# Half of the output projection's weights outside the slab ring, in buffers of the expert-row gathers, and the query slabs earlier in the ring

**Profiler page.** How to read it: one execution, slowest core, us unless ns; L and a number is a source line. 1 busy time by engine, 2 the same in 40 slices (tenths; PEclk the granted TensorE clock), 3 DMA queues, 4 the chain that set the end, 5 groups by cost and what they waited for, 6 DMA issues and landing times.

```text
span 1678.8 us, 19131 instructions
## 1 busy us (share of the span) xinstructions
PE 1358.5 (81%) x7116; PEld 778.7 (46%) x7116; DVE 781.9 (47%) x1894; ACT 449.6 (27%) x1221; POOL 320.0 (19%) x272
## 2 busy tenths in 40 slices
PE   5999999998787787869988866799986665766576
PEld 3467886696444444435545322386832221221122
DVE  2102773437787786878888886527320010010001
ACT  1111214312353343445444334215110000000000
POOL 0000000003344344443445454202000000000000
PEclk7999999999999999899999999899988888887887
DMA  9547336918999999999999999853579999999996
GB/s 391 229 194 290 132 115 268 410 55 340 422 411 422 422 418 422 414 411 369 398 421 421 421 418 421 327 183 118 213 300 429 426 430 428 428 429 427 430 429 268
DMA packets 60268, 583.46 MB, mean 348 GB/s; under 512 B 6688, under 2 KB 7072, under 8 KB 8096
## 3 DMA queue, kind: packets, MB, share of 16 engines
q1 hardware_dynamic: 21456, 304.56, 43.9%
q0 software_dynamic: 36864, 268.45, 38.8%
q10 hardware_dynamic: 1872, 9.45, 1.5%
HBM read 581.39 MB, written 1.05 MB: 347 GB/s over the span
## 4 chain that ended last, share of the span: by engine, by line
DMA 45%; PE 38%; DVE 10%; ACT 4%; issue 3%; POOL 1%; SPq 0%; DVEq 0%; ACTq 0%; PEldq 0%; POOLq 0%
PE ps L1024 35%; DMA big<-peer_uv,big 19%; DMA slab<-w_stream 14%; DMA big<-w_stream 11%; DVE big L2105 4%; PE ps L1270 1%; POOL big L617 1%; ACT big L868 1%; PE ps L1278 1%; ACT big L864 1%; DVE stat L1981 1%; DVE big L2116 1%; DVE big L2053 0%; PE ps L1181 0%; ACT big L860 0%
## 5 line engine op out<-in xcount | busy, mean ns | idle before, releaser
L1024 PE MATMUL ps<-big 128*128 128x512 f32 (+2 forms) x2074 | 629.8, 571 | 176.9 <-ACT big L868 122.4
L1024 PEld LDWEIGHTS ps<-big 128*128 128x128 f32 (+1 forms) x2074 | 261.6, 178 | 501.5 <-ACT big L868 217.6
L617 POOL DMA_INDIRECT big<-peer_uv,big x256 | 309.0, 1207 | 756.5 <-DVE big L2089 386.1
L2105 DVE CUSTOM_DVE_ANT_0 big<-big 128x1024 f32<-128x1024 f32 x256 | 311.0, 1226 | 130.3 <-DMA big<-peer_uv,big 126.6
L1024 PE MATMUL ps<-slab,big 128*32 128x512 f32 x768 | 115.0, 735 | 72.6 <-DMA slab<-w_stream 70.0
L1024 PE MATMUL ps<-hT,slab 128*128 128x128 f32 (+1 forms) x1152 | 169.1, 305 | 1.1 <-ACT hT L667 1.1
L1024 PEld LDWEIGHTS ps<-hT,slab 128*128 128x128 f32 x1152 | 157.4, 193 | 19.4 <-issue 10.4
L860 ACT ACTIVATE big<-big 128x1 f32<-128x1 f32 x256 | 51.5, 201 | 345.4 <-DVE big L2105 344.8
L2320 DVE TENSOR_TENSOR big<-big,ps 128x512 f32<-128x512 f32 x8 | 5.5, 688 | 216.2 <-PE ps L1024 216.2
L1024 PEld LDWEIGHTS ps<-slab,big 128*32 128x32 f32 x768 | 23.7, 121 | 153.6 <-DMA slab<-w_stream 106.4
L988 ACT ACTIVATE big<-ps,mod,gain 128x128 f32<-128x128 f32 x32 | 12.0, 456 | 309.1 <-PE ps L1024 309.1
(11 more groups left out here) (343 smaller groups left out, 1236.4 us busy)
## 6 DMA issues: line engine op xcount, KB each, us to landing
slab<-w_stream SPq DMA_DIRECT2D x95, 2048.0 KB, 15.4
big<-w_stream SPq DMA_DIRECT2D x37, 2048.0 KB, 32.1
scratch<-w_stream SPq DMA_DIRECT2D x12, 2048.0 KB, 32.5
big<-peer_uv,big POOLq DMA_INDIRECT x256
big<-w_stream ACTq DMA_DIRECT2D x1, 2048.0 KB, 13.8
big<-rpb ACTq DMA_DIRECT2D x1, 1536.0 KB, 6.4
cst<-consts ACTq DMA_DIRECT2D x1, 1312.0 KB, 16.5
xT<-x_t SPq DMA_DIRECT2D x1, 1024.0 KB, 6.6
```

The costliest lines, as they stand in the source:

```text
L617: nc.gpsimd.indirect_dma_start(out=uv[b], out_offset=None, in_=peer_uv, in_offset=bass.IndirectOffsetOnAxis(ap=idxu[:, s:s + 1], axis=0)). ...
L1024: ins = nc.tensor.matmul(*a, **kw)
L2105: V.tensor_tensor_reduce(out=u, in0=u, in1=xtok, scale=1.0, scalar=0.0, op0=ALU.mult, op1=ALU.add, accum_out=dots[:, s:s + 1]).then_inc(do ...
```

**Old kernel.**

| what | value |
|---|---|
| time, median of three runs | 1680.54 us (1679.93 to 1681.13) |
| time of the profiled execution | 1680.59 us |
| its span, first to last instruction | 1678.8 us |
| mean granted TensorE clock | 0.927 |
| PE / DVE / ACT / POOL busy | 81% / 47% / 27% / 19% |
| HBM read | 581.39 MB, 347 GB/s over the span |
| DMA issued by GpSimd (the gathers) | 268.45 MB, 38.8% of 16 engines' span |
| slab loads, SyncE's queue | 95 into `slab`, 37 into `big`, 12 into `scratch`, 2048.0 KB each |
| chain that ended last: largest shares | DMA 45%, PE 38%, DVE 10% |

**Computes.**

```python
# end of the token mixer: m from the mLSTM, a from attention, both 512 wide
y = (sigmoid(g_m) * (m @ w_branch_m) + sigmoid(g_a) * (a @ w_branch_a)) @ w_out
x = x + g1 * y
# PEER, on h = modulate(rms(x)), blocks of 128 tokens
q = (xb @ w_query).reshape(128, 8, 2, 128)
s = einsum('mhpd,hpnd->mhpn', q, sub_keys)
# top 16 of each half, top 16 of their sums: idx, and g = softmax(top)
act = gelu(einsum('mhkd,md->mhk', expert_u[idx], xb))
x = x + g2 * einsum('mhk,mhkd->md', g * act, expert_v[idx])
```

**Change tried.** The two w_out slabs get separate places. Columns 512 to 1023 (`S_OUT_HIGH`) stay in the ring; columns 0 to 511 (`S_OUT_LOW`) leave it and are loaded by ScalarE's queue into `out_low`, which covers positions 4 and 5 of the row buffers, once attention's last head is filled. The slab order gets shorter by one there, so each query slab takes the ring place of its predecessor. The order of the row buffers changes so that positions 4 and 5 are gathered into as the sixth and seventh; the gather of slot 5 waits until four w_out chains of tile 1 are done, and four of them, not three, run ahead of slot 0. The load of `bm` is issued one attention unit earlier, and the wait of the next `extra[0]` load is moved by two slots.

```diff
-ROW_AT = (4, 2, 3, 0, 5, 6, 1)
+ROW_AT = (6, 2, 3, 0, 1, 4, 5)
 S_BA = S_ADA2 + 2 * ADA_SLABS - ADA_MIXED
-S_OUT = S_BA + 1
-S_QUERY = S_OUT + 2
+S_OUT_HIGH = S_BA + 1
+S_QUERY = S_OUT_HIGH + 1
 S_BM = S_G2 + 1
-N_SLABS = S_BM + 1
+S_OUT_LOW = S_BM + 1
+N_SLABS = S_OUT_LOW + 1
-OUT_AT = (None, None, None, 1, 2, 8, 9, 10)
+OUT_AT = (None, None, None, None, 2, 8, 9, 10)
+        out_low = at(big, 8192, SLAB).rearrange("p (k n) -> p k n", k=KD)
...
             sp.wait_ge(dot_ready, SLOTS_P)
-            sp.wait_ge(slot_summed, summed_before(SLOTS_P - 5))
+            sp.wait_ge(slot_summed, summed_before(SLOTS_P - 3))
             sp.dma_start(extra[0], w_stream[S_G2]).then_inc(g2_loaded, 16)
...
                 if s == 1:
                     pool.wait_ge(branch_filled, 3)
-                if s == 6:
+                if s == 4:
                     pool.wait_ge(branch_filled, 5)
+                if s == 5:
+                    pool.wait_ge(y_filled, KD + 4)
...
-                    if blk == 0 and u == 12:
+                    if blk == 0 and u == 11:
                         act.dma_start(at(big, 4096, SLAB), w_stream[S_BM]).then_inc(bm_loaded, 16)
...
             attention(0)
+            act.wait_ge(head_filled, UNITS)
+            act.dma_start(at(big, 8192, SLAB), w_stream[S_OUT_LOW]).then_inc(out_low_loaded, 16)
...
             def out_chain(t, j, dst):
-                w = k_view(S_OUT + j // 4)
+                w = k_view(S_OUT_HIGH) if j >= 4 else out_low
...
             pe.wait_ge(merged_ready, 2)
+            pe.wait_ge(out_low_loaded, 16)
             for j in range(KD):
                 out_chain(0, j, bank(Y0_BANKS[j // 2], P, j % 2 * P))
...
                 out_chain(1, j, bank(6 + j // 4, P, j % 4 * P))
-                if j % 4 == 3:
+                if j == KD - 1:
                     slab_done()
```

More of the change, by code:

```diff
@@ L366, in two_block_kernel @@
         bm_loaded = sem("bm_loaded")
+        out_low_loaded = sem("out_low_loaded")
         cond_loaded = sem("cond_loaded")
@@ L2417 @@
     for s in range(2):
-        put(S_OUT + s, a["w_out"][0][:, s * 512:(s + 1) * 512])
+        put((S_OUT_LOW, S_OUT_HIGH)[s], a["w_out"][0][:, s * 512:(s + 1) * 512])
         put(S_OUT2 + s, a["w_out_2"][0][:, s * 512:(s + 1) * 512])
```

**Estimate beforehand.** The prediction took the gathers' stretch, 387 to 1077 us, to be bound by transfers at 417 GB/s. Its terms, 5.0 + 1.1 = 6.1 us, took 1680.5 to 1674.5 us, with a range of 1671 to 1679 us.

**Effect.** The kernel needs nearly the same time, 0.32% less.

The kernel after takes 1675.1 us (median of eight runs, 1673.1 to 1676.7), against 1680.84 us for the kernel before, measured beside it (eight runs, 1676.8 to 1682.3). The ratio is 0.9968, 95% interval 0.9958 to 0.9979, so the change makes the kernel faster by 0.32%: 5.4 us by the ratio, 5.7 us by the two medians. The profiled execution spans 1673.8 us; before it was 1678.8.

What follows compares the result with a forecast made beforehand.

Steps and rivals of the forecast that it cites:

- The term of the removed slab: In the stretch where rows are gathered, one slab load fewer: 2.1 MB at 417 GB/s, 5.0 us less.
- The step to it: With one output half outside the ring, each query slab loads one release earlier, so the load at 405.11 us leaves the gathers.
- The term of the branch weights: In attention's tail, weights issued one unit earlier land in time, so TensorE's 1.12 us wait goes: 1.1 us less.
- The later gathers of slots 5 and 6: Issued about 398 us instead of 393, they cost nothing: 7.3 MB, or 17.5 us of transfers, are still in flight.
- The new load of the output half: 2 MB loaded near 329 us, wanted only near 349 us, while the DMA engines turn almost idle.
- the strongest case for slower: Moved loads compete with the ring's last; TensorE waits, sixth gather late; two 5 us gaps give 1684 us; slower: chance 0.07.
- The moved wait ahead of the next block's gate slab: At the end of the gathers, this wait ends before the gate slab load's other wait does.
- What follows the gathers only shifts: After the gathers, the rest of the kernel was claimed only to shift; no term in the sum.

**Why the prediction was right.**

**The main cause.** The kernel is 5.4 us faster mainly because 2.1 MB less is moved while the expert rows are gathered. That stretch, 691 us before the change, is bound by transfers: the DMA engines are busy nearly throughout, at 411 GB/s on the mean (417 from 480 to 700 us before the change, 421 after it), and a slab loaded beside the gathers lengthens it by its own transfer time. The load that the release of the first output slab used to set off, at 405 us, is gone; the 2 MB that replace it are loaded at 330 us, when the DMA engines are about to fall idle. Both halves of this were shown separately. With only the loads of two query slabs put back to their old places the kernel took 0.999 of the time before (0.9981 to 0.9999), not 0.9968. With two more slabs beside the gathers it took 1.0024, 4.7 us more for each slab; with two more slabs just ahead of them it took 0.9962, so there they cost nothing. The Trainium skill, in DMA: Bandwidth & Descriptors, under "Issuing engines are not separate DMA queues", says that transfers issued by different engines interleave on the same 16 DMA engines; the traces agree, as a 2 MB load issued by SyncE took about 12 us to land beside GpSimd's gathers, and it cost them about 5.

**The sum.** The forecast was 6.1 us less, 5.0 for the slab and 1.1 for the branch weights, and a time of 1674.5 us (1680.5 less 6.1 is 1674.4). Measured were 5.4 us by the ratio and 1675.1 us. Both terms were found again in the traces, but that the total came within a microsecond is partly luck, as single traces scatter by 2 us.

**The term of the removed slab** (5.0 us, forecast from 2.1 MB at 417 GB/s) was right in kind and, within the scatter, in size. The length of the gathers' stretch, from the first gather's issue to the last dot product, goes with the bytes moved in it. Six traces, of the kernels before and after and of four variants of the latter, give: 6 slabs beside the gathers, 685.2, 686.0 and 683.6 us; 7 slabs, 691.0 and 688.7 us; 8 slabs, 696.5 us. The means are 684.9, 689.9 and 696.5, steps of 4.9 and 6.6 us (5.8 on average). The traces scatter by 2 us at equal bytes, since the mean rate lies between 411.1 and 412.8 GB/s, so a single pair (5.8 us before against after, 3.5 with the old load places) does not size it better. The step to it, that each query slab is loaded one release earlier, holds for the first three of the four: the fourth still follows the last output chain of tile 1, just ahead of 435.25 us before and of 432.45 us after. That changes nothing in the count of slabs beside the gathers, which is one less.

**The term of the branch weights** (1.1 us, from TensorE's wait for them) was right in kind and near in size. The wait is gone, and the way from attention's last transposes to the first gather fell from 59.96 to 58.60 us, 1.36 us. It is 58.60 to 58.61 us in the traces of all three variants that kept the early issue, so this difference is not scatter. What the kernel with the old places of the query loads kept of the gain, 0.1% (0.01 to 0.19%), fits it. The forecast didn't see that without the earlier issue the new kernel would have paid more than the old one, and that the price grows faster than the wait. With the weights issued one unit later in the changed kernel they landed 15.0 us after their issue, not 13.8; the output half was issued 2.1 us before they landed, which is the likely reason, though no run isolates it. TensorE stood 2.29 us, and, counted from the same transposes, the first gather came 2.8 us later than before the change, 4.2 us later than after it: of the 2.8 us, 1.2 are the longer wait and 1.6 are matmuls at a lower clock (9.01 against 7.38 us for the same 64).

**The later gathers of slots 5 and 6 cost nothing**, as forecast. They wait for TensorE's output chains, whose weights lie in their buffers. The sixth was issued at 397.78 us, after a wait of 5.25 us, and the DMA engines were busy at 420 GB/s from 390 to 400 us with the five gathers and the slab in flight.

**The new load of the output half is in time**, as forecast, but with little room. The forecast had it run while the DMA engines are almost idle, from 340 to 360 us. It was issued at 330.0 us, when they were still busy with the ring's last slabs (438 GB/s from 332 to 336 us in the kernel before), landed at 345.2 and was read at 348.3, with 3.1 us left. So the strongest case for slower, that the two moved loads hold back the ring's last ones and TensorE stands for the output half, did not come about.

**The moved wait ahead of the next block's gate slab** costs nothing, as forecast: that load is issued at 1071.27 us, directly behind the last dot product, as at 1077.57 before.

**"What follows the gathers only shifts"** holds within scatter. From that gate load to the end it took 601.2 us before and 602.5 after; over all six traces it is 601.2 to 603.8, in no order of the change. In the profiled pair this and a start that happened to be 0.9 us later (the same group of projections at 199.94 and 200.84 us, ahead of all that the change touches, and the same attention transposes at 326.60 and 327.50 us) take 2.2 us off the 7.2 us gained between the transposes and the gate load, and leave the 5.0 us of the spans.

What stays open: how much of the 4.2 us that the late branch weights cost ahead of the gathers reaches the end. The medians show 1.1 us and the ratios 1.7 us, with an interval from about -1 to 4. Nor does any run put back the order of the row buffers or the extra output chain alone; the 0.1% left with the old places of the query loads bounds what they and the branch weights give together.

**What to carry to other kernels.**

Ask of each transfer in which stretch it lies, and not only how large it is: here 2 MB cost 4.7 us in a stretch that keeps the DMA engines full and nothing in one that leaves them idle. In a ring of four slots, one slab taken out moves the loads just behind it one release earlier (here three query slabs) and leaves those farther back where they were; the gain is whatever load thereby crosses from the full stretch to the idle one. Buffers that a long stretch needs last can hold weights until it starts, if what is in flight covers the later start (here 7.3 MB for a delay of 5 us).

**What the runs showed of the hardware.**

A wait of TensorE can cost more than its length. In the kernel before, after 1.12 us of standing before the chains with the branch weights, the granted clock stayed at 1.00 and 64 matmuls took 7.38 us. In the changed kernel with the branch weights issued one unit later again, TensorE stood 2.29 us there; the granted clock was then 0.68 over the 4 us from 332 to 336 us, a mixture of the two levels 1.2 and 2.4 GHz, and the same 64 took 9.01 us. These are one trace of each. The same stage of both (us, length, busy time and count of PE, PEld, DVE, ACT and POOL, granted clock, DMA share, GB/s), first in the kernel before, then in the one with the later issue:

```profile
332.00:336.00 4.00, 4.00 (x38) 4.00 (x38) 0.00 (x0) 0.00 (x0) 0.00 (x0) 1.00 1.04 438
```

```profile
332.00:336.00 4.00, 4.00 (x27) 4.00 (x27) 0.00 (x0) 0.00 (x0) 0.00 (x0) 0.68 1.04 438
```

In the same 4 us TensorE ran 38 matmuls in the one and 27 in the other. By the Trainium skill, TensorE: Matmul & The Clock Gate, Part 1, the array's clock is gated to half rate when the engine has not been busy; the traces agree in direction, as the clock fell after the longer stand.

DMA from HBM held 417 and 421 GB/s over the 220 us from 480 to 700 us, in the kernels before and after, on this one core. The Trainium skill, DMA: Bandwidth & Descriptors, under "Where 436 GB/s comes from", names about 358 GB/s, a core's share of its HBM stack, as what binds transfers between HBM and SBUF; here, with no other core of the program running, the measured rate is higher and decides.
